# Expert results added straight into the output rows, without a last sum

### Which function is being tuned?

```python
gp = softmax(hf @ w_group + b_group); gval, gidx = top_k(gp, 1)
el = (hf @ w_router + b_router)            # only the chosen group's 8 experts are kept
ev, eidx = top_k(el, 2); ew = softmax(ev) * gval
expert_id, weight = gidx * 8 + eidx, ew
...
def expert_block(xb, e):                   # 128 slots of one expert
    gu = xb @ w_gate_up[e]                 # 1024 -> 2 x 512
    return (silu(gu[:, :512]) * gu[:, 512:]) @ w_down[e]     # 512 -> 1024
...
out = zeros.at[buf_tok].add(ys * buf_w[:, None])
return x + out
```

### What does the change do?

`combine2` and the scratch tensor `x4` are gone: the residual rows are written into `out` by the stage before. Each expert's rows of `out` are gathered into `y`, VectorE adds the weighted result to them out of PSUM, and GpSimd scatters `y` back. The index of an empty slot is beyond the last row, and such rows are left out by the bounds check. GpSimd waits for each scatter before it issues the gather of the next expert's rows. Token rows are gathered in front of the scatter. `route2` computes two more tables (the output row and the weight of each slot) and clears one block of scratch, not 16. The sum over `ye` remains in `experts2_over`, inside the branch for blocks beyond 128 slots.

```diff
 # route2
-                for b in range(NOVER):
-                    sp.dma_start(ye_over[b * P:(b + 1) * P, :], zero[:, :]).then_inc(s["cleared_ye"], 16)
-                sp.wait_ge(s["cleared_ye"], 16 * NOVER)
+                sp.dma_start(ye_zero[:, :], zero[:, :]).then_inc(s["cleared_ye"], 16)
+                sp.wait_ge(s["cleared_ye"], 16)
...
+                pe.wait_ge(s["weighed"], 1)
+                for j in range(2 * NT):
+                    last = nc.tensor.matmul(bank[4][:, 0:E2], at_row[:, j, :], weighed_block[:, j, :], start=(j == 0), stop=(j == 2 * NT - 1))
+                last.then_inc(s["weights_mm"], 1)
...
-                step(V.tensor_copy(dest[:, :], places))
+                V.scalar_tensor_tensor(weighed_block[:, :, :], at_block[:, :, 0:E2], 0.5,
+                                       weight[:, :].unsqueeze(2).to_broadcast([P, 2 * NT, E2]), ALU.is_gt, ALU.mult).then_inc(s["weighed"], 1)
+                step(V.tensor_scalar(od[:, :], places, -float(SLOTS), None, ALU.add))
+                step(V.scalar_tensor_tensor(od[:, :], places, float(E2 * P) - 0.5, od[:, :], ALU.is_gt, ALU.mult))
+                step(V.tensor_scalar(dest[:, :], od[:, :], float(NOVER * P), None, ALU.add))
...
+                step(V.tensor_scalar(spare[:, :], bank[7][:, 0:E2], 0.5, float(2 * T), ALU.is_lt, ALU.mult))
+                V.scalar_tensor_tensor(to_row[:, :], bank[7][:, 0:E2], -1.0, spare[:, :], ALU.add, ALU.add).then_inc(s["counted"], 1)
+                dve.wait_ge(s["weights_mm"], 1)
+                V.tensor_copy(slot_w[:, :], bank[4][:, 0:E2]).then_inc(s["counted"], 1)
 # experts2_own
-                def store(e):
-                    sp.wait_ge(s["y_ready"], 2 * e + 2)
-                    sp.dma_start(ye[e * P:(e + 1) * P, :], y[:, :]).then_inc(s["stored"], 16)
...
-                for e in range(1, E2):
+                def gather_tokens(e):
                     pool.wait_ge(s["x_tr"], 2 * e)
                     pool.indirect_dma_start(out=xs[:, :], out_offset=None, in_=h[:, :],
                                             in_offset=bass.IndirectOffsetOnAxis(ap=idx[:, e:e + 1], axis=0)).then_inc(gathered, 16)
+
+                def gather_sums(e):
+                    pool.indirect_dma_start(out=y[:, :], out_offset=None, in_=out[:, :],
+                                            in_offset=bass.IndirectOffsetOnAxis(ap=to_row[:, e:e + 1], axis=0),
+                                            bounds_check=T - 1, oob_is_err=False).then_inc(sums_in, 16)
+
+                def scatter_sums(e):
+                    pool.wait_ge(s["y_ready"], 2 * e + 2)
+                    pool.indirect_dma_start(out=out[:, :], out_offset=bass.IndirectOffsetOnAxis(ap=to_row[:, e:e + 1], axis=0),
+                                            in_=y[:, :], in_offset=None, bounds_check=T - 1, oob_is_err=False).then_inc(sums_out, 16)
+                    pool.wait_ge(sums_out, 16 * (e + 1))
+
+                nc.gpsimd.memset(y[:, :], 0.0).then_inc(s["y_blank"], 1)
+                pool.wait_ge(s["y_blank"], 1)
+                gather_sums(0)
+                gather_tokens(1)
+                gather_tokens(2)
+                for e in range(E2):
+                    if e + 3 < E2:
+                        gather_tokens(e + 3)
+                    scatter_sums(e)
+                    if e + 1 < E2:
+                        gather_sums(e + 1)
...
                 def result(e):
-                    if e:
-                        dve.wait_ge(s["stored"], 16 * e)
+                    dve.wait_ge(sums_in, 16 * (e + 1))
                     dve.wait_ge(s["piece_mm"], down(e, 1) + 1)
                     for c in range(2):
-                        nc.vector.tensor_copy(y[:, c * BANK:(c + 1) * BANK], y_bank[c][:, :]).then_inc(s["y_ready"], 1)
+                        half = y[:, c * BANK:(c + 1) * BANK]
+                        nc.vector.scalar_tensor_tensor(half, y_bank[c][:, :], slot_w[:, e:e + 1], half, ALU.mult, ALU.add)\
+                            .then_inc(s["y_ready"], 1)
```

More of the change, by code:

```diff
@@ L55, in fill @@
     return out, at
-CONST, CW = fill(0, [("ident", 128), ("pair", 128), ("pairx", 128), ("ones", 128), ("lower", 128), ("rev", 128),
+CONST, CW = fill(0, [("ident", 128), ("pairx", 128), ("ones", 128), ("lower", 128), ("rev", 128),
                      ("axrot", 128), ("idc", 64),
@@ L4259, with route2 @@
 SLOTS = (E2 + NOVER) * P
-def route2(nc, bank, cst, tok, hT, router, ye_over, dest, weight, eid, idx, ahead, xs, hi, lo, w_gate_up, h, gathered):
+def route2(nc, bank, cst, tok, hT, router, ye_zero, dest, weight, eid, idx, to_row, slot_w, ahead, xs, hi, lo, w_gate_up, h, gathered):
     G, W = GROUPS, GROUPS + E2
@@ L4274, in route2 @@
         at_row, at_block = st.sb("at_row", [P, 2 * NT, P]), st.sb("at_block", [P, 2 * NT, NB])
+        weighed_block = st.sb("weighed_block", [P, 2 * NT, E2])
+        tok1 = st.sb("tok1", [P, NT])
         bl = st.sb("bl", [P, 3, 2 * NT])
@@ L4290, in route2 @@
         df = st.sb("df", [P, 2, NT])
+        od = st.sb("od", [P, 2 * NT])
+        spare = st.sb("spare", [P, E2])
         ef = st.sb("ef", [P, NOVER + 1])
@@ L4293, in route2 @@
         names = ("l_mm", "l_ev", "tr", "chain", "g_sub", "g_exp", "e_sub", "e_exp", "sums", "r_mm", "zeroed", "cleared_ye",
-                 "placed", "slots_mm", "counted", "listed", "top", "rest")
+                 "placed", "slots_mm", "weighed", "weights_mm", "counted", "listed", "top", "rest")
         s = {n: st.sem(n) for n in names}
@@ L4371, in _ @@
                 V = nc.vector
+                step(V.tensor_scalar(tok1[:, :], tok, 1.0, None, ALU.add))
                 dve.wait_ge(s["tr"], 1)
@@ L4452, in _ @@
                 for k in range(2):
-                    step(V.tensor_tensor(at_block[:, k * NT:(k + 1) * NT, :], at_block[:, k * NT:(k + 1) * NT, :], over(tok, NB), ALU.mult))
+                    step(V.tensor_tensor(at_block[:, k * NT:(k + 1) * NT, :], at_block[:, k * NT:(k + 1) * NT, :], over(tok1[:, :], NB), ALU.mult))
                 V.tensor_tensor(at_row[:, :, :], iota128.unsqueeze(1).to_broadcast([P, 2 * NT, P]),
                                 bl[:, 2, :].unsqueeze(2).to_broadcast([P, 2 * NT, P]), ALU.is_equal).then_inc(s["placed"], 1)
-                step(V.tensor_copy(dest[:, :], places))
+                V.scalar_tensor_tensor(weighed_block[:, :, :], at_block[:, :, 0:E2], 0.5,
[3 more added lines that the diff above has]
+                step(V.tensor_scalar(dest[:, :], od[:, :], float(NOVER * P), None, ALU.add))
                 step(V.tensor_tensor(ob[:, :, :], cn[:, 1, :].unsqueeze(1).to_broadcast([P, NOVER, E2]),
@@ L4467, in _, with experts2_over @@
                 dve.wait_ge(s["slots_mm"], 1)
-                V.tensor_copy(idx[:, 0:NB], bank[7][:, 0:NB]).then_inc(s["listed"], 1)
-                V.tensor_copy(idx[:, NB:NB + 1], bank[7][:, 0:1]).then_inc(s["counted"], 1)
-def experts2(nc, bank, name, cst, h, w_gate_up, w_down, ye, idx, first, blocks, gathered, before, eid=None):
+                V.tensor_scalar(idx[:, 0:NB], bank[7][:, 0:NB], -1.0, 0.0, ALU.add, ALU.max).then_inc(s["listed"], 1)
+                V.tensor_scalar(idx[:, NB:NB + 1], bank[7][:, 0:1], -1.0, 0.0, ALU.add, ALU.max).then_inc(s["counted"], 1)
+                step(V.tensor_scalar(spare[:, :], bank[7][:, 0:E2], 0.5, float(2 * T), ALU.is_lt, ALU.mult))
+                V.scalar_tensor_tensor(to_row[:, :], bank[7][:, 0:E2], -1.0, spare[:, :], ALU.add, ALU.add).then_inc(s["counted"], 1)
+                dve.wait_ge(s["weights_mm"], 1)
+                V.tensor_copy(slot_w[:, :], bank[4][:, 0:E2]).then_inc(s["counted"], 1)
+def experts2_over(nc, bank, cst, h, w_gate_up, w_down, ye, idx, gathered, eid, out, dest, weight, rows_in, out_stored):
     LB = 2
-    with Stage(nc, name) as st:
+    R = 4
+    first, blocks, before = E2, NOVER, E2
+    with Stage(nc, "moe2o") as st:
         w = st.sb("w", [P, LB, 3, 8 * BANK])
@@ L4484, in experts2 @@
         y = st.sb("y", [P, LB, D])
+        xt, g = st.sb("out_rows", [P, R, D]), st.sb("g", [P, R, 2, D])
+        out_in = [st.sem(f"out_in{i}") for i in range(R)]
+        added, done = st.sem("added"), st.sem("done")
         names = ("turns", "cur_ready", "x_in", "x_tr", "xT_ev", "gu_mm", "sg_ready", "hid_ready", "h_tr", "hT_ev", "y_mm", "y_ready")
@@ L4501, in expert @@
         def expert(sp, b):
-            return b if eid is None else sp.value_load(eid[0:1, ds(b, 1)], min_val=0, max_val=E2 - 1)
+            return sp.value_load(eid[0:1, ds(b, 1)], min_val=0, max_val=E2 - 1)
         def weights_and_stores(sp):
@@ L4513, in store @@
                 sp.sem_inc(s["turns"], 1)
-                sp.dma_start(ye[ds(it * (LB * P) + (first + k) * P, P), :], y[:, k, :]).then_inc(stored[k], 16)
+                sp.dma_start(ye[ds(it * (LB * P) + k * P, P), :], y[:, k, :]).then_inc(stored[k], 16)
             with sp.Fori(0, TURNS - 1) as it:
@@ L4530, in weights_and_stores @@
```

(60 more changed lines are left out.)

### Where does the old version spend its time?

The page is one execution under the profiler, slowest core; times in us unless marked ns, Lnnn a source line. Parts: engine busy times, 40 slices in busy tenths (PEclk is TensorE's granted clock), DMA queues, the critical chain, the costliest instruction groups (busy, mean ns, idle before and its releaser), DMA issues. The chain is left out here.

```text
span 4476.6 us, 74367 instructions
## 1 busy us (share of the span) xinstructions
PE 3899.1 (87%) x30460; PEld 3133.4 (70%) x30460; DVE 2710.8 (61%) x3945; ACT 2061.9 (46%) x3488; POOL 457.4 (10%) x357
## 2 busy tenths in 40 slices
PE   6999887869997688999959889899989987899994
PEld 4888654458886556888848667677768765688883
DVE  4231254666665567999961478455543445799995
ACT  4111023645553336777741245455542353577772
POOL 0000012210102200111100044000000000011111
PEclk8999888889998789999979999999999998899997
DMA  5442312652223458999952323322223306899996
GB/s 211 143 146 92 124 53 74 192 160 81 76 77 127 143 205 308 399 391 394 397 186 76 104 89 117 117 76 68 67 99 99 135 7 237 323 412 411 412 410 261
DMA packets 366905, 838.95 MB, mean 187 GB/s; under 512 B 32015, under 2 KB 232143, under 8 KB 316134
## 3 DMA queue, kind: packets, MB, share of 16 engines
q1 hardware_dynamic: 348990, 784.04, 47.6%
q0 software_dynamic: 11520, 41.95, 2.9%
q10 hardware_dynamic: 6056, 8.19, 0.6%
HBM read 673.12 MB, written 160.97 MB: 186 GB/s over the span
## 5 line engine op out<-in xcount | busy, mean ns | idle before, releaser
L4832 DVE TENSOR_TENSOR ahead_lo<-ahead_raw,ahead_hi 128x2048 fp32r<-128x2048 f32 x190 | 424.0, 2285 | 34.0 <-ACT ahead_hi L4785 34.0
L515 PE MATMUL psum<-proj_hi,proj_w 128*128 128x512 f32 (+2 forms) x1440 | 409.9, 370 | 13.0 <-DVE proj_w L557 11.4
L4785 ACT ACTIVATE ahead_hi<-ahead_raw 128x2048 fp32r<-128x2048 f32 x190 | 354.3, 1917 | 40.8 <-PE psum L4744 40.8
L515 PEld LDWEIGHTS psum<-proj_hi,proj_w 128*128 128x128 f32 (+1 forms) x1440 | 259.3, 188 | 66.3 <-DVE proj_w L557 11.8
L515 PE MATMUL psum<-proj_lo,proj_w 128*128 128x512 f32 (+2 forms) x720 | 265.6, 369 | 0.0
L3051 DVE TENSOR_TENSOR moe_lo<-ahead_raw,moe_hi 128x2048 fp32r<-128x2048 f32 x96 | 219.0, 2289 | 23.6 <-ACT moe_hi L2999 23.4
L3051 DVE TENSOR_TENSOR moe_lo<-lT,moe_hi 128x2048 fp32r<-128x2048 f32 x96 | 218.8, 2289 | 21.5 <-ACT moe_hi L2999 21.5
L2999 ACT ACTIVATE moe_hi<-ahead_raw 128x2048 fp32r<-128x2048 f32 x96 | 184.1, 1919 | 70.9 <-PE psum L2952 70.9
L526 DVE COPY proj_out<-psum 128x512 f32<-128x512 f32 (+2 forms) x45 | 28.7, 638 | 309.9 <-PE psum L515 309.9
L2999 ACT ACTIVATE moe_hi<-lT 128x2048 fp32r<-128x2048 f32 x96 | 183.9, 1919 | 65.8 <-PE psum L2952 65.8
L1838 DVE COPY_PREDICATED chunks_X<-chunks_msk,psum 128x128 f32<-128x128 int32 x400 | 107.4, 302 | 137.7 <-PE psum L1588 127.0
(11 more groups left out here) (680 smaller groups left out, 9832.2 us busy)
## 6 DMA issues: line engine op xcount, KB each, us to landing
ahead_raw<-in_w_gate_up SPq DMA_DIRECT2D x128, 1024.0 KB, 9.8
ahead_raw<-in_w_down SPq DMA_DIRECT2D x100, 1024.0 KB, 8.4
lT<-in_w_gate SPq DMA_DIRECT2D x36, 1024.0 KB, 9.8
ahead_raw<-in_w_up SPq DMA_DIRECT2D x32, 1024.0 KB, 10.5
lT<-in_w_up SPq DMA_DIRECT2D x32, 1024.0 KB, 10.3
ahead_raw<-in_w_gate SPq DMA_DIRECT2D x28, 1024.0 KB, 9.4
lT<-in_w_down SPq DMA_DIRECT2D x28, 1024.0 KB, 8.5
chunks_pr<-prim SPq DMA_DIRECT2D x40, 512.0 KB, 4.0
```

The source lines that it names most:

```text
L515: ins = nc.tensor.matmul(bank[e * nch + c][0:width, 0:n], l, r, start=(k == 0 and i == 0), stop=(k == KD - 1 and i == 2))
L4785: nc.scalar.activation(hi[:, n % R], raw(n), ACT.Copy).then_inc(s["hi_ready"], 1)
L4832: nc.vector.tensor_tensor(lo[:, n % R], raw(n), hi[:, n % R], ALU.subtract).then_inc(s["lo_ready"], 1)
```

### What were the times without the change?

| | |
|---|---|
| timed, median of 3 | 4491.64 us |
| profiled execution, its own time | 4478.44 us |
| span of the profile | 4476.6 us |
| in 3900 to 4400 us (500 us of the expert loop): PE busy | 500.00 us |
| same stretch: VectorE (DVE) / ScalarE (ACT) / GpSimd (POOL) busy | 471.90 / 370.07 / 62.92 us (POOL x27) |
| same stretch: granted clock of TensorE, share of the 16 DMA engines, rate | 1.00, 1.00, 405 GB/s |
| in 4435 to 4445 us (last sum): DMA share, rate | 1.02, 410 GB/s |
| software DMA queue in 3900 to 4400 us (the gathers of token rows) | 6.9% of the engines' time, 14.16 MB |

### Did it help?

The edit cost 0.91% of the run time.

The changed kernel took 4530.47 us (median of 4 runs, 4524.26 to 4546.56), the kernel before 4493.4 us beside it (4 runs). The ratio is 1.0091, with a 95% interval of 1.0069 to 1.0112 (the two medians alone give 1.0082, 37.1 us). The profiled executions took 4524.26 us after and 4478.44 us before.

What follows compares the result with a forecast made beforehand. The prediction took TensorE to bound the expert loop at 17.9 us per expert, with the new 16.5 us chain fitting inside. About 45 us won at the tail, less 5 and 1 us of allowances, led to 4452 us, within 4437 to 4505.

Steps and rivals of the forecast that it cites:

- the loop ran at TensorE's pace before: Expert loop of the second mixture of experts: TensorE never idle, so 17.9 us from one result copy to the next.
- The chain was seen: Expert loop, single result tile: result, scatter landed, next gather landed, next result; about 16.5 us, just fitting into 17.9.
- 7 to 8 us for each landing: Scatter and gather in the expert loop: half-filled slots halve both transfers, against 10.2 us for a full gather.
- 1.3 us for the rest: Chain in the expert loop: 1.3 us for the result, beside the two landings.
- a landing follows the rows: Expert loop: empty slots are skipped, 64 of 128 filled on average, which halves both transfers to 7 to 8 us.
- The last sum: Tail after the expert loop: 48 us removed, from 4428.6 to 4476.6 us, all on the path; skipping it gives about 45.
- 2 to 4 us more than the old store: Tail: scattering the last block, one issue and a lightly loaded landing, costs 2 to 4 us more than the store.
- The strongest way to the other side: Expert loop: skipped rows save no time, 31 experts lose 2 us or more each, about 4510 us; chance of slower 0.18.
- moved rows cost nothing: Expert loop: skipping empty slots keeps the bytes per expert as they were, with no time set aside for them.
- The 5 us allowed for experts with many tokens: Expert loop: experts of many tokens run over the 17.9 us step; 5 us allowed in all.
- the 1 us for the longer routing: Routing of the second mixture of experts: 1 us allowed because it gets longer.

### Why was the prediction wrong?

The main cause of the slower time is a chain through one result tile: an expert's scatter must land, then the gather of the next expert's rows must land, before VectorE may write the next result. (A landing is the time from a DMA's issue to its completion.) The loop took 20.26 us per expert where TensorE had needed 17.74, 78.0 us more in all, and VectorE's own waits for the gather sum to 77.5 us. The prediction was 4452 us; 4530.47 us were measured.

- That the loop ran at TensorE's pace before, 17.9 us per expert, was right. With the chain cut and no row moved it ran at 17.82 us again.
- The chain was seen, and its length was the step that failed. The prediction took 7 to 8 us for each landing, as half the rows are skipped, and 1.3 us for the rest: 16.5 us, inside 17.9. Measured were landings of 8.8 and 8.2 us and 3.3 us for the rest, 20.3 us. The two landings were taken 1.8 us too short and the rest 2.0 us, as the handovers between the engines were put at nothing; either alone takes the chain past 17.9 us, to 18.3 or 18.5. Of the 3.3 us the chain of waits shows the two additions (1.41), the handover from VectorE to GpSimd (0.83 us, from 4395.04 to 4395.87) and 0.8 us from the scatter's landing to the issue of the gather (4066.39 to 4067.18).
- Behind the landings stood a rule that does not hold here: that a landing follows the rows. With every row skipped and the chain kept, scatter and gather still landed in 8.2 and 6.8 us; with all 128 rows gathered, in place of half, the gather's 8.2 us did not change. In the changed kernel itself, with rows, they landed in 3.2 to 4.5 us once the weights had ended. What a landing costs in this loop is, by these rows, mostly the wait among 1 MB weight loads; no run tried the chain without them.
- The last sum was sized nearly right, what came in its place was not. The prediction put the stage at 48 us and the new end at 2 to 4 us more than the old store, 45 us net. The kernel before with that stage left out took 4438.98 us against 4484.56, 45.6 us less. The change collected only 37.0 us, since the loop now ends in a scatter: from the last result to the end it needs 17.7 us, and the kernel without the sum 8.0. Of these 9.7 us GpSimd, the last engine, drained for 7.8 us behind the scatter (4510.3 to 4518.1 us), where before the change it drained at 4374 us, unseen.
- The strongest way to the other side was named as it came: a chain of 20 to 21 us, with VectorE stalled behind it. It was priced at 62 us of loss against 45 of gain; 78.0 against 37.0 were measured.
- That moved rows cost nothing, since the bytes per expert stay the same, was not quite right either. With the chain cut, but the rows moved, an expert took 18.47 us, against 17.82 with no row moved: 0.65 us, 20 us in all. Whether the changed kernel pays any of it, with its DMA engines at 0.93, is not shown.
- The 5 us allowed for experts with many tokens and the 1 us for the longer routing have no run of their own.

The chain as the cause is shown by three readings. The changed kernel's own chain of waits runs through scatter and gather for some 60% of the loop. With a second result tile and the rows gathered an expert earlier from a tensor that nothing writes, so with the same transfers and no such chain, the time per expert fell to 18.47 us and the kernel to 0.9988 of the one before. And with the chain kept and all 128 rows gathered, the landings grew from 17.0 to 17.9 us and the time per expert from 20.26 to 21.02, 3.3 and 3.1 us above them, while in the two kernels without the chain landings plus 3.2 us would have been too long by 3.0 and 0.8 us.

### What carries over to other kernels?

A gather that must follow a scatter's landing is a loop of two landings; compare it with the time of one step, with landings measured in the loaded loop and with every handover counted, before it replaces a single store whose landing fits into the step. Skipping rows shortened the landings little here: from 17.0 to 15.0 us for the two when no row was moved at all. A stage that is taken off the end gives its time only if the new last instruction ends as cheaply as the old one.

### What did the runs show of the hardware?

- A scatter whose rows are all out of bounds is not free: 144 packets, 2.1 to 3.4 us behind the last weights and 8.2 us among the weight loads. The Trainium skill, page "DMA: Bandwidth & Descriptors", section "Queues, rings and completion order", says that each DMA engine takes turns between the queues that have work, a whole packet at a time. The trace agrees so far as it goes: an empty transfer took more than twice as long while the weights streamed, with the DMA engines at 0.97.
- GpSimd's drain at the end of the block took 7,819 ns in all five kernels that end in a scatter, with rows or without, against 2,587 ns in the kernel before and in the one without the sum. The last indirect DMA had landed just before the drain in both kinds. The first kind has 96 indirect DMAs since the drain before, the second 32, and an earlier block with 32 drained for 2,670 ns; but the block of the last sum, with fewer, drained for 17,714 ns, so no rule is shown. What the drain waits for doesn't show in the trace.
- The full gather of token rows took 10.3 us in the changed kernel, right behind the gather of the output rows in the same queue, and 6.8 us when that gather moved no rows; in the kernel before, with no such gather ahead of it and the DMA engines at 1.00, it took 10.2 us.
